# First five units of a hybrid streaming step: another division of the rotary and norm work among the engines

## The edit

It acts on what comes before the scores. The sums of the rotations of units 0 to 4 go from GpSimd to VectorE (`rope_sum`); GpSimd keeps the cosine products. Of the squares' sums of the first two chunks VectorE makes one level (two adds of 1024 elements for each chunk), and TensorE adds the four slices that are left, with four times as many matmuls in `mean_squares`, whose first call stands after unit 0 in place of after unit 1. The tables of the first chunk are scaled before the spreads of the other two chunks, which now stand at the end of unit 3. The swaps come at other steps of units 3 to 5, the splits of weight pieces 4 to 7 are spread over units 1 to 6, and unit 1 is evacuated before pieces 4 to 7 are split. The evacuation of the head weights (`wi32`, `wsel`) goes from unit 6 to unit 5, where the last query's rotation is finished ahead of the unit's own evacuation.

```diff
-SWAPS = {(3, 1, 2): [0], (4, 0, 4): [1], (5, 0, 3): [2], (5, 0, 6): [3], (6, 0, 3): [4], (8, 0, 1): [5],
+SWAPS = {(3, 1, 7): [0], (4, 0, 7): [1], (4, 1, 7): [2], (5, 0, 0): [3], (5, 0, 4): [4], (8, 0, 1): [5],
...
+ROPES_AT.update({4: [2, 3], 5: [4], 6: []})
...
-EVAC_FIRST = [n for n in range(2, FIRST["v"]) if n != SCORES_AT]
-SPLIT_AT = {-1: [0, 1, 2, 3], 1: [4], 2: [5, 6], 3: [7], 7: [8], 8: [9], 9: [10], 10: [11], 11: [12],
+EVAC_FIRST = [n for n in range(2, FIRST["v"]) if n not in (LAST_QI + 1, SCORES_AT)]
+HIGHS_AT = {1: [4, 5], 2: [6]}
+LOWS_AT = {1: [4], 2: [5], 4: [6]}
+SPLIT_AT = {6: [7], 7: [8], 8: [9], 9: [10], 10: [11], 11: [12],
...
-                pe.wait_ge(x_added[c], (3, 4, 3)[c])
-                for i, (c_, t0, m) in enumerate(MS_TILES):
-                    if c_ == c:
-                        last = pe.matmul(bank((6, 7, 7)[c])[0:m, i:i + 1], src[:, 0, t0:t0 + m], per_feature[:, :],
-                                         start=(t0 == 0 and c < 2), stop=True, skip_group_check=True)
+                pe.wait_ge(x_added[c], (2, 2, 3)[c])
+                slices = ((0, 1, 4, 5), (0, 1, 4, 5), (0,))[c]
+                for k in slices:
+                    for i, (c_, t0, m) in enumerate(MS_TILES):
+                        if c_ == c:
+                            last = pe.matmul(bank((6, 7, 7)[c])[0:m, i:i + 1], src[:, k, t0:t0 + m], per_feature[:, :],
+                                             start=(k == 0 and t0 == 0 and c < 2), stop=(k == slices[-1]),
+                                             skip_group_check=True)
...
-                        if (n, g, k) == (3, 0, 6):
+                        for m in SWAPS.get((n, g, k), []):
+                            swap(m)
+                        if (n, g, k) == (3, 1, 7):
                             spread_rstd(1)
                             spread_rstd(2)
-                        for m in SWAPS.get((n, g, k), []):
-                            swap(m)
...
-                if n == 1:
+                if n == 0:
                     mean_squares(0)
...
+                if n == LAST_QI + 1:
+                    act.wait_ge(wi_done, 1)
+                    act.activation(wi32, bank(7)[:, 0:8], ACT.Identity,
+                                   scale=xcol[:, OWN_TILE:OWN_TILE + 1]).then_inc(wi_evac, 1)
...
-                pieces = [4, 5, 6, 7] if n == 1 else [] if n in (2, 3) else SPLIT_AT.get(n, [])
-                soon = [] if name in ("k", "q") else pieces
+                pieces = (HIGHS_AT if n <= LAST_QI + 1 else SPLIT_AT).get(n, [])
+                soon = [] if name in ("k", "q") or n <= LAST_QI else pieces
...
+            def rope_sum(n):
+
+                r = ROPE_OF[n]
+                dve.wait_ge(cos_done, r + 1)
+                dve.wait_ge(sin_done, r + 1)
+                dve.tensor_tensor(rope_out(n), tiles(ra[r % 2], n), tiles(rb[r % 2], n), ALU.add).then_inc(rope_done, 1)
+
...
-            for i, n in enumerate((4, 2, 1)):
-
-                dve.wait_ge(*((x_added[0], i) if i else (x_squared[0], 4)))
-                x_add(dve, 0, 0, n, n)
+            for i in range(2):
+
+                dve.wait_ge(x_squared[0], 2 * i + 2)
+                x_add(dve, 0, 4 * i, 4 * i + 2, 2)
...
-            dve.wait_ge(x_added[1], 2)
-            x_add(dve, 1, 0, 4, 2)
             dve.wait_ge(x_squared[2], 1)
             x_add(dve, 2, 0, 4, 4)
-            dve.wait_ge(x_added[1], 3)
-            x_add(dve, 1, 0, 1, 1)
...
-            dve.wait_ge(ident_loaded, 16)
+            dve.wait_ge(ident_loaded, 32)
+            w_low(1)
             dve.wait_ge(rstd_ready, 1)
             rstd_diag(0, 4)
-            w_low(1)
...
             w_low(2)
+            scale_tables(0)
             dve.wait_ge(rstd_ready, 2)
             rstd_diag(1, 4)
             rstd_diag(2, 2)
-            scale_tables(0)
             w_low(3)
+            rope_b(0)
             scale_tables(1)
             scale_tables(2)
+            rope_sum(0)
...
-                    rope_b(m)
+                    if m > LAST_QI:
+                        rope_b(m)
...
-                for p in SPLIT_AT.get(n, []):
+                if n in (3, 4, 5):
+                    rope_b(n - 1)
+                    rope_sum(n - 1)
+                if n in (2, 3, 4):
+                    index_key_low(n - 2)
+                if n == 2:
+                    rope_b(1)
+                    rope_sum(1)
+                for p in (LOWS_AT if n <= LAST_QI + 1 else SPLIT_AT).get(n, []):
                     w_low(p)
-                for m in ROPES_AT.get(n, []):
+                for m in (n - 1,) if n in (4, 5) else ROPES_AT.get(n, []):
                     if UNITS[m][0] in ("qi", "q"):
                         query_low(m)
-                    if UNITS[m][0] == "ki":
-                        index_key_low(m)
```

More of the change, by code:

```diff
@@ L450, in _ @@
             sp.dma_start(ident[:, :], a["consts"][:, P:2 * P]).then_inc(ident_loaded, 16)
-            sp.dma_start(perm[:, :], a["consts"][:, 0:P]).then_inc(consts_loaded, 16)
+            sp.dma_start(perm[:, :], a["consts"][:, 0:P]).then_inc(ident_loaded, 16)
             load_piece(2)
@@ L523, in rope_c @@
                 pool.wait_ge(sin_done, r + 1)
+                if n == LAST_QI + 1:
+                    pool.wait_ge(rope_done, r)
                 res = rope_out(n)
@@ L543, in _ @@
                 for m in ROPES_AT.get(n, []):
-                    rope_c(m)
+                    if m > LAST_QI:
+                        rope_c(m)
                 if n in ROPE_OF:
@@ L645, in swap @@
                 if r == 0:
-                    pe.wait_ge(consts_loaded, 48)
+                    pe.wait_ge(ident_loaded, 32)
                     pe.wait_ge(tables_scaled, 2)
@@ L1171, in _ @@
                 if n == SCORES_AT:
-                    act.wait_ge(wi_done, 1)
-                    act.activation(wi32, bank(7)[:, 0:8], ACT.Identity,
-                                   scale=xcol[:, OWN_TILE:OWN_TILE + 1]).then_inc(wi_evac, 1)
                     for h in range(HEADS):
@@ L1533, in _ @@
                     mask_ties(0)
-                for p in SPLIT_AT.get(n, []):
+                if n in (3, 4, 5):
[7 more added lines that the diff above has]
+                for p in (LOWS_AT if n <= LAST_QI + 1 else SPLIT_AT).get(n, []):
                     w_low(p)
-                for m in ROPES_AT.get(n, []):
+                for m in (n - 1,) if n in (4, 5) else ROPES_AT.get(n, []):
                     if UNITS[m][0] in ("qi", "q"):
                         query_low(m)
-                    if UNITS[m][0] == "ki":
-                        index_key_low(m)
                 if n == 1:
-                    dve.wait_ge(consts_loaded, 48)
+                    dve.wait_ge(consts_loaded, 32)
                     dve.wait_ge(own_rs_ready, 1)
@@ L1545, in _ @@
                                       ALU.mult).then_inc(wpick_ready, 1)
-                if n == SCORES_AT:
+                if n == LAST_QI + 1:
                     dve.wait_ge(wi_evac, 1)
@@ L1552, in _ @@
                                              op1=ALU.mult).then_inc(wsel_ready, 1)
+                if n == SCORES_AT:
                     for h in range(HEADS):
```

## The computation

```python
xn = _rms_norm(x, g_attn)          # x * rsqrt(mean(x*x) + eps) * g
q, k, v, qi, ki, wi, u, vs = split(xn @ w_in)
def _rope(x, pos):                 # applied to q, k, qi, ki
    x1, x2 = x[..., :half], x[..., half:]
    return concatenate([x1 * cos - x2 * sin, x2 * cos + x1 * sin])
rel = relu(einsum('bthd,bsd->bths', qi, ki))
score = einsum('bths,bth->bts', rel, wi) * idx_scale     # then top 256 per query
```

## The kernel as it stood

| | before |
|---|---|
| time, median of 3 | 392.74 us (391.98 to 392.78) |
| profiled execution, its own time | 390.8 us |
| its span on the slowest core (core 6) | 388.9 us |
| spans of the eight cores | 386.1 to 388.9 us |
| TensorE busy | 335.0 us, 86% |
| VectorE busy | 285.8 us, 73% |
| ScalarE busy | 247.0 us, 64% |
| GpSimd busy | 113.6 us, 29% |
| granted TensorE clock from 13 to 24 us, 24 to 33 us, 33 to 44 us | 0.97, 0.66, 0.84 |
| granted TensorE clock from 44 to 56 us, 56 to 67 us, 67 to 90 us | 1.00, 0.88, 0.91 |
| busy TensorE in 56 to 67 us (11 us) | 6.07 us |
| share of time in which the DMA engines are busy, 13 to 33 us, 67 to 90 us | 0.97 to 0.98, 0.15 |

### Its profile

The page is one execution under the profiler, slowest core; times in us unless marked ns, Lnnn a source line. Parts: engine busy times, 40 slices in busy tenths (PEclk is TensorE's granted clock), DMA queues, the critical chain, the costliest instruction groups (busy, mean ns, idle before and its releaser), DMA issues.

```text
span 388.9 us, 8347 instructions; the slowest of 8 cores (386.1 to 388.9 us)
## 1 busy us (share of the span) xinstructions
PE 335.0 (86%) x3325; PEld 227.8 (59%) x3325; DVE 285.8 (73%) x460; ACT 247.0 (64%) x419; POOL 113.6 (29%) x119
## 2 busy tenths in 40 slices
PE   0658994999999999996988798879679999999993
PEld 0226852334434444446442525669669999999993
DVE  1599853557889558888898776676459999979752
ACT  2996223634786468886387775665368888878640
POOL 0002764001667652212336710000243232330000
PEclk9978998899999999997899989999669999999996
DMA  7998799200223021012652516904448999999901
GB/s 173 309 265 277 215 305 266 91 0 2 79 99 109 7 69 54 7 49 90 212 159 75 211 55 196 328 21 156 173 162 272 299 343 341 335 301 311 346 10 56
DMA packets 22590, 66.35 MB, mean 171 GB/s; under 512 B 4264, under 2 KB 6248, under 8 KB 22296
## 3 DMA queue, kind: packets, MB, share of 16 engines
q1 hardware_dynamic: 20904, 64.54, 51.7%
q10 hardware_dynamic: 1456, 0.70, 0.6%
q0 software_dynamic: 192, 0.59, 0.6%
HBM read 64.52 MB, written 1.30 MB: 169 GB/s over the span
## 4 chain that ended last, share of the span: by engine, by line
PE 33%; DVE 23%; issue 18%; ACT 13%; POOL 7%; DMA 3%; SPq 0%; ACTq 0%; POOLq 0%; DVEq 0%
PE PS L611 9%; PE PS L612 9%; PE PS L613 9%; DVE sb_wl L1263 6%; DVE rd L1322 4%; ACT sb_wh L995 3%; POOL ring L525 3%; DMA rx<-xT 3%; PE PS L826 2%; ACT rd L1087 2%; DVE rn L1411 2%; POOL rn L602 1%; DVE rd L1384 1%; DVE rk L421 1%; POOL rk L531 1%
## 5 line engine op out<-in xcount | busy, mean ns | idle before, releaser
L611 PE MATMUL PS<-rn,sb_wh 128*128 128x132 f16 (+2 forms) x744 | 148.1, 242 | 26.5 <-DVE sb_wl L1263 18.5
L612 PE MATMUL PS<-rn,sb_wh 128*128 128x132 f16 (+2 forms) x744 | 148.2, 241 | 0.0
L613 PE MATMUL PS<-rn,sb_wl 128*128 128x132 f16 (+2 forms) x744 | 147.6, 241 | 0.0
L611 PEld LDWEIGHTS PS<-rn,sb_wh 128*128 128x128 f16 x744 | 73.4, 100 | 40.9 <-issue 23.5
L1263 DVE SCALAR_TENSOR_TENSOR sb_wl<-sb_raw,sb_wh 128x1024 f16<-128x1024 f32 x58 | 70.7, 1244 | 17.1 <-ACT sb_wh L995 16.9
L612 PEld LDWEIGHTS PS<-rn,sb_wh 128*128 128x128 f16 x744 | 73.6, 100 | 12.4 <-issue 4.9
L613 PEld LDWEIGHTS PS<-rn,sb_wl 128*128 128x128 f16 x744 | 73.6, 100 | 10.7 <-issue 2.2
L995 ACT ACTIVATE sb_wh<-sb_raw 128x1024 f16<-128x1024 f32 x58 | 59.0, 1046 | 13.9 <-DMA sb_raw<-w 10.0
L1263 DVE SCALAR_TENSOR_TENSOR sb_wl<-rx,sb_wh 128x1024 f16<-128x1024 f32 x41 | 48.9, 1229 | 1.5 <-ACT sb_wh L995 1.5
L1087 ACT ACTIVATE rd<-rs,sb_small 4x1056 f16<-4x1056 f32 x31 | 36.2, 1168 | 18.1 <-DVE sb_small L1330 18.1
L1322 DVE TENSOR_SCALAR_CACHE_REDUCE rd<-rs,sb_small 128x1024 f16<-128x1024 f32 (+1 forms) x33 | 42.1, 1276 | 6.4 <-ACT rs L1136 5.9
(11 more groups left out here) (227 smaller groups left out, 560.1 us busy)
## 6 DMA issues: line engine op xcount, KB each, us to landing
sb_raw<-w SPq DMA_DIRECT2D x58, 512.0 KB, 7.0
rx<-w SPq DMA_DIRECT2D x41, 512.0 KB, 10.3
rx<-xT SPq DMA_DIRECT2D x4, 512.0 KB, 9.1
rx<-xT SPq DMA_DIRECT2D x2, 1024.0 KB, 15.0
rx<-cache_kT SPq DMA_DIRECT2D x1, 2048.0 KB, 12.2
rx<-cache_v SPq DMA_DIRECT2D x1, 2048.0 KB, 18.3
rr<-rope SPq DMA_DIRECT2D x2, 530.0 KB, 9.4
rd<-xT SPq DMA_DIRECT2D x1, 528.0 KB, 6.7
```

Source lines behind the costliest of these rows:

```text
L611: pe.matmul(out, wht, xht, start=first, stop=False, **kw)
L612: pe.matmul(out, wht, xlt, start=False, stop=False, **kw)
L613: return pe.matmul(out, wlt, xht, start=False, stop=last, **kw)
```

## Expected

Until the scores, TensorE was taken as bound by what other engines hand it. The squares' part, an earlier scores start and about 1 us back summed to 4 to 8 us; 5.7 taken, giving 387.0 us, range 383.6 to 391.2.

## On the chip

Faster: a run takes 1.2% less time than it did.

The undisturbed executions of the changed kernel took 0.988 times those of the kernel before (interval 0.985 to 0.991): 387.8 us against 392.4 us as medians, the changed ones 386.6 to 388.3 us. Two further executions of the changed kernel, at 399.0 and 401.2 us, had a lower granted clock on one die and are left out, as are such executions, and in two profiles the cores of such dies, in all that follows. The change makes the kernel faster by about 4.7 us.

A forecast was written before the change was run, and what follows sets the result against it.

The forecast's parts named there:

- The wait before the scores goes away: Before the scores: TensorE's 4.93 us wait for the head weights ends, as 0.6 us VectorE sums and earlier head weights ready the queries.
- Slower, if VectorE's longer queue delays the weight pieces and the clock falls: Units 4 to 6: late pieces 4 and 5 cool TensorE's clock to 0.43 us per matmul, ending near 395 us; slower 0.09.
- The head weights a unit earlier: Before the scores: with head weights a unit earlier and sums on VectorE, queries should be ready before unit 6 ends.
- Where the scores start, 60 to 62 us: After units 5 and 6, 5.2 us each with swaps between: scores start near 60 to 62 us instead of 66.59.
- piece 5's low part: VectorE's order before the scores: this low part, ended near 49.2 us before, stands behind more work, out at about 48.4 us.
- The squares' part wins 1 to 3 us: Pause before unit 1: low parts about 2.9 us sooner, sixteen products about 3.3 us, second chunk 2.5 us more; net 1 to 3 us.
- The clock behind the pause: Behind the 3.98 us pause before unit 1: matmuls at 0.43 us, not 0.22; if clock stays up, unit 1 ends 3 to 4 us sooner.
- One microsecond back for piece 7: Ahead of the first score: splitting weight piece 7 there takes about 1 us of the gain back.
- The gain reaches the end: From scores to kernel end: the search starts earlier; of 4 to 8 us won at the scores, 5.7 us taken for the end.
- the first term: Pause before unit 1 and the second chunk: fewer VectorE adds and more one-column products on TensorE, net 1 to 3 us won.

## Afterwards

### Why the prediction was right, and where it wasn't

**The main cause.** TensorE no longer stands idle before the indexer's scores, behind which a search starts whose first count on VectorE is the mark used below. Before, it waited 4.5 to 5.2 us there on every core; in the changed kernel it doesn't wait at all. Two runs show it from both sides. The kernel before with the sums of the first five rotations moved to VectorE, and nothing else changed, lost all but 1.25 to 1.43 us of that wait and took 0.9875 times as long as before, no worse than the whole change (0.988 and 0.990 in two comparisons). The changed kernel with the head weights back in unit 6 waited 3.27 us again on every core and had a ratio of 0.999: nothing was left of the gain. Of the 4.5 us won at the first count, 2.9 are the earlier start of the scores and 1.5 their faster run, as the clock no longer falls behind a wait.

**The wait before the scores goes away: right.** The prediction gave two reasons, the faster sums and the earlier head weights. The first is enough by itself in the old order. The new order, too, removes the wait by itself: with the sums back on GpSimd the scores followed unit 6 at once. The first sine product ran at 42.2 us in that run, for 46.9 before (means of the cores), as the first chunk's tables are scaled first; and from there to the head weights VectorE stood idle for 5.3 us in all, for 9.2 before, as other work of its own now lies between a rotation's steps. That reading comes from the two timelines; no run takes the two apart. Sums and order shorten the same chain, so their gains don't add up: 4.9 us at the first count for the sums alone, 3.0 for the rest alone, 4.5 for both.

**Slower, if VectorE's longer queue delays the weight pieces and the clock falls: the delay came, the fall did not.** The prediction named this as its strongest way to a slower kernel. In the changed kernel TensorE does wait for the low parts of pieces 4 and 5, 1.74 and 0.20 us on every core, but the clock stays at 1.00 up to the scores. With the sums back on GpSimd the waits were 1.14 and 1.25 us, the clock fell to 0.50 behind them (53 to 56 us), and unit 5 took 7.76 us for 6.07. That is all of the 1.5 us by which that run's first count came later than the changed kernel's (85.6 for 84.1). By these marks the sums on VectorE are worth the clock in the new order, and not a wait before the scores. Why the clock fell there, and not behind 1.25 us of wait before the scores in the run with the sums alone, isn't shown.

**The head weights a unit earlier: right, but as a condition.** With the sums alone on VectorE they stayed in unit 6, and the whole gain was there with 1.25 to 1.43 us of wait left; whether moving them would win that too didn't run. In the change they have to move, because it also puts the split of a weight piece (1.06 us on ScalarE, 1.31 on VectorE) between unit 6 and the scores: behind unit 6's evacuation and that split they made TensorE wait 3.27 us.

**Where the scores start, 60 to 62 us: too early.** It was 63.1 us on average and 63.7 on the slowest core. Units 5 and 6 with their swaps took 11.2 us, as the prediction had them (5.2 us each, and swaps), so the mis-sized term is the start of unit 5: 48.7 to 50.7 us follow from the forecast, and it was 51.8, for 49.7 before. The prediction looked at piece 5's low part, forecast for 48.4 us. It ended at 52.3 us on the slowest core, 3 us later than before, but TensorE waited only 0.20 us for it. What held TensorE back was piece 4's low part, which the sum left out: it ended at 49.1 us for 46.4, and TensorE waited 1.74 us for it. VectorE now has the first rotation's sine product and its sum ahead of it (0.69 and 0.68 us), and stands idle for 0.99 us before them, until TensorE's swap is done. The one-column products aren't the cause, as both waits stood unchanged with the old sums of the squares.

**The squares' part wins 1 to 3 us: this step failed.** VectorE did bring the low parts 3 us sooner (20.3 for 23.5 us), as forecast. But the 16 products took 3.6 to 4.4 us and not 3.3 (the four before take 0.95 us by their row, and not 0.83), so that unit 1 started at 24.84 us for 24.27 on the slowest cores, and the clock did not stay up. TensorE had no idle time in the trace from 20.6 us on, and still its granted clock was 0.50 from 25 to 30 us, as in the kernel before with its pause. Over the eight cores that clock was 0.72 on average, before and after. Unit 1 was forecast to end 3 to 4 us sooner; it ended 0.5 us sooner on average (31.0 for 31.6 us), and unit 3 began no sooner (37.9 for 37.8), as the same products for the second chunk took 3.7 us and more where four took 1.0. The part alone took 391.5 us where the kernel before took 391.4, in one execution. In the whole change its removal moved the first count by 0.3 to 0.5 us, but the ratio from 0.988 and 0.990 to 0.995; a worth of up to 2 us in the time of the slowest core stays open, and it would not come by the way that the prediction gave.

**The clock behind the pause: left out of the sum.** The prediction saw that a pause is followed by products at 0.43 us, and used it for unit 1, where it failed. It didn't use it for the scores, where it held: before, the first products of the scores were 0.43 us apart on the slowest core, at a clock of 0.57. With 22 throw-away products of 128x512 in the pause, and nothing else changed, the scores started at the same time, the first count came 1.6 us sooner, and the kernel took 0.995 times as long. With the head weights back in unit 6 the same wait of 3.27 us was followed by a fallen clock on six cores, which took 22.5 us to the first count, and by a clock of 1.00 on two, which took 20.8. By the Trainium skill, "TensorE: Matmul & The Clock Gate", section "What's actually happening", the throttled state is the default and activity releases it. The filled pause agrees, at a clock of 1.00 behind it for 0.57.

**One microsecond back for piece 7: mostly hidden.** From the start of the scores to the first count the changed kernel took 21.0 us, and 20.8 us with the same clock in the two kernels that have this split elsewhere, so it cost 0.2 us.

**The gain reaches the end: right.** Of 4.5 us at the first count, 3.95 us are in the mean span of the cores and 4.7 us in the time. The forecast of 5.7 us was made of one term that did not come in the way described (1 to 3 us), one whose start of the scores was 1 to 3 us too early, and one that was left out (1.6 us); that the total came within 1 us owes something to these cancelling. The sum itself doesn't say how the first term enters: a start at 60 to 62 us for 66.59 is 4.6 to 6.6 us, less 1 us for piece 7, and the stated 4 to 8 us come out only if the 1 to 3 us are added once more.

What stays open: what the squares' part is worth in the whole change, between 0 and 2 us; why the clock falls behind one wait and not behind another of the same length; and what the new order wins with the squares' part also undone and the sums on GpSimd, which didn't run.

### What to carry to other kernels

Before a chain is shortened in several places at once, each place should be tried alone: here one small part, five sums moved to the faster engine, brought everything, and nothing is shown to have been won by the many other moves on top of it (mean span 383.0 us with the sums alone, 383.9 with all of them). When work is put in front of a point that a busy engine waits for, look at what tiny jobs stand behind it in the queues; an instruction of 0.15 us behind an evacuation of 0.60 us and 2.4 us of splitting cost the whole gain. A pause of TensorE is to be priced with the slower products behind it.

### What was not expected of the hardware

- The clock fell without a pause in the trace. Sixteen one-column products in 32-bit fill 20.6 to 24.8 us without a gap, counted as busy, and the clock is 0.50 in the 5 us behind them, while 22 products of 128x512 over 4.9 us keep it at 1.00. With the squares' part alone, on core 5, it held until 25.5 us and then fell. The clock in 25 to 30 us was under 1.00 on each of the 32 cores that ran these products in five profiles. Of the 32 cores that stood idle at this place instead, in four profiles, five kept it at 1.00, with pauses of 2.48 to 2.92 us; the others, with 2.84 to 4.80 us, did not. So for the clock the one-column products were no better than standing still.
- A sum of 128x512 in 32-bit took GpSimd 3.26 and 2.12 us in the kernel before, the first of them while VectorE split two weight pieces (48.1 to 50.4 us). A product of the same size took it 1.31 us in the changed kernel at 60.3 us, when VectorE was mostly idle. VectorE takes 0.69 us. The Trainium skill, "GPSIMD Engine Reference", section "4.1 Engine selection", gives elementwise work with two inputs to VectorE, with GpSimd about 2 times slower. The trace agrees for the quiet case (1.31 over 0.69 is 1.9) and shows 4.7 for the crowded one. The same page of the Trainium skill, section "1. Specifications", says that GpSimd's interfaces to the on-chip memory SBUF are shared with VectorE, with contention when VectorE's instruction has two inputs there. The slow sum beside VectorE's two-input splits fits that, but no run here isolates it.
